# Expert 0 takes its weights from the dead buffers last, an earlier spread of a row, a ring unit loaded in two transfers

### What does this kernel compute?

```python
def moe_ffn(h, w_router, b_router, w_e1, b_e1, w_e2, b_e2):
    logits = h @ w_router + b_router
    top_v, top_i = lax.top_k(logits, TOP_K)          # 4 of 32
    top_w = jax.nn.softmax(top_v, axis=-1)
    ...
    def expert_block(args):                          # xb: the tokens of expert e
        gu = xb @ w_e1[e] + b_e1[e]                  # w_e1[e]: 1024 x 2048
        g, u = jnp.split(gu, 2, axis=-1)
        g = jnp.minimum(g, SWIGLU_LIMIT)
        u = jnp.clip(u, -SWIGLU_LIMIT, SWIGLU_LIMIT)
        act = g * jax.nn.sigmoid(SWIGLU_ALPHA * g) * (u + 1.0)
        out = act @ w_e2[e] + b_e2[e]                # w_e2[e]: 1024 x 1024
        return out * wts.astype(out.dtype)[:, None]

def reference(...):
    ...
    y = moe_ffn(h.reshape(B * S, D), ...)
    x = x + gt2 * rms_norm(y, g_post_ffn[l])         # the product of gt2 and this gain is one row, "g2"
```

### Which lines change?

Expert 0 multiplies k = 2 to 7, which lie in the ring, before k = 0 and 1, which lie in `z_lru` and `z_k`. The load of the ring's ninth expert unit (expert 1, k = 6 and 7) becomes two transfers of 1 MB; each waits for one freed slot instead of both, and the second half's semaphore is the unit's usual one plus a new one for the other. The spread of g2 goes to `z_p` instead of `z_k`; ScalarE issues it in the routing chain, ahead of the softmax, and no longer after the first four experts.

```diff
-        g2_bc = z_k[:, 0:1024]
+        g2_bc = z_p[:, 0:1024]
...
+                        if first and r == 1 and m == E1_CHUNKS - 2:
+
+                            for i, s in enumerate((landed[n % RING], first_half_unit)):
+                                sp.wait_ge(chunk_used, FIRST_USED + AHEAD + 1 + i)
+                                sp.dma_start(ring[:, n % RING + i, :], w_e1[r, m // 2][:, SLOT * i:SLOT * (i + 1)]).then_inc(s, 16)
+                            continue
...
-                    for k in range(KT):
-                        if k == 0:
-                            pe.wait_ge(hsel_done, done + 1)
+                    pe.wait_ge(hsel_done, done + 1)
+                    order = [*range(AHEAD, KT), *range(AHEAD)] if first and r == 0 else [*range(KT)]
+                    for k in order:
                         early = first and r == 0 and k < AHEAD
                         if early:
                             pe.wait_ge(ahead_landed, 16 * 2)
                         elif k % 2 == 0:
                             wait_expert_unit(pe, r, k, turn)
+                        if first and r == 1 and k == KT - 1:
+                            pe.wait_ge(first_half_unit, 16)
                         w = ahead[k] if early else ring[:, expert_slot(r, k), :]
...
                         if not early:
                             mm.then_inc(chunk_used, 1)
+                        elif k == order[-1]:
+                            mm.then_inc(ahead_used, 1)
...
                     dve.wait_ge(chunk_used, turn * (UNROLL * EXPERT_CHUNKS) + (FIRST_USED + r * EXPERT_CHUNKS + E1_CHUNKS))
+                    if first and r == 0:
+                        dve.wait_ge(ahead_used, 1)
...
             u_t_out(1, 1)
+            act.wait_ge(rows_out_2, 16 * 4)
+            act.wait_ge(u_ready, 4)
+            spread(GT2, g2_bc, g2_spread)
             act.wait_ge(top_done, TT)
...
-            def spread_g2():
-                act.wait_ge(rows_out_2, 16 * 4)
-                act.wait_ge(chunk_used, FIRST_USED + AHEAD + 1)
-                spread(GT2, g2_bc, g2_spread)
-
-            more = all_experts(act, experts, between=spread_g2)
+            more = all_experts(act, experts)
```

More of the change, by code:

```diff
@@ L264, in layer @@
         bias_split, ahead_landed = sem("bias_split"), sem("ahead_landed")
+        ahead_used = sem("ahead_used")
+        first_half_unit = sem("first_half_unit")
         y_ps, zero_set = sem("y_ps"), sem("zero_set")
@@ L293, in expert_slot, with all_experts @@
             return (FIRST + r * EXPERT_CHUNKS + m) % RING
-        def all_experts(eng, body, pool=None, between=None):
+        def all_experts(eng, body, pool=None):
             groups = EXPERTS // UNROLL
             body(0, 0, None, first=True)
-            if between is not None:
-                between()
             with eng.Fori(0, groups - 1) as q:
@@ L793, in experts @@
                                 mm = pe.matmul(ps[64 * c:64 * (c + 1), 4 + b, :], hsel[:, k % 4, k // 4, :],
-                                               w[:, b * D + 512 * c:b * D + 512 * (c + 1)], start=False, stop=(k == KT - 1),
+                                               w[:, b * D + 512 * c:b * D + 512 * (c + 1)], start=False, stop=(k == order[-1]),
                                                tile_position=(0, 64 * c))
```

### Where does the old version spend its time?

The page is one execution under the profiler, slowest core; times in us unless marked ns, Lnnn a source line. Parts: engine busy times, 40 slices in busy tenths (PEclk is TensorE's granted clock), DMA queues, the critical chain, the costliest instruction groups (busy, mean ns, idle before and its releaser), DMA issues.

```text
span 1182.6 us, 13917 instructions
## 1 busy us (share of the span) xinstructions
PE 1116.7 (94%) x5479; PEld 495.0 (42%) x5479; DVE 347.0 (29%) x805; ACT 171.9 (15%) x391; POOL 21.1 (2%) x35
## 2 busy tenths in 40 slices
PE   7999999999999999999999999999999999999996
PEld 4788888453333333333333333333333333333332
DVE  2497578342221121121111111111111111111113
ACT  3146752220100000000000000000000000000002
POOL 1012000000000000000000000000000000000000
PEclk9999999999999999999999999999999999999999
DMA  9999944859999999999999999999999999999993
GB/s 332 377 377 353 384 152 178 299 188 412 427 430 426 426 429 427 428 428 430 427 428 430 427 427 430 428 427 430 428 427 430 429 427 429 430 427 428 430 428 163
DMA packets 65700, 462.23 MB, mean 391 GB/s; under 512 B 5450, under 2 KB 30466, under 8 KB 40965
## 3 DMA queue, kind: packets, MB, share of 16 engines
q1 hardware_dynamic: 62704, 456.16, 93.5%
q10 hardware_dynamic: 2965, 5.64, 1.4%
HBM read 460.72 MB, written 1.06 MB: 391 GB/s over the span
## 4 chain that ended last, share of the span: by engine, by line
PE 58%; DMA 36%; SPq 2%; DVE 2%; ACT 1%; issue 1%; DVEq 0%; ACTq 0%
DMA ring<-in_w_e 35%; PE ps L793 20%; PE ps L821 12%; PE ps L537 9%; PE ps L760 3%; PE ps L722 3%; PE ps L657 2%; PE ps L779 2%; SPq L323 1%; PE ps L473 1%; DMA ring<-in_w_in 1%; PE ps L753 1%; PE ps L810 1%; PE ps L806 1%; PE ps L535 1%
## 5 line engine op out<-in xcount | busy, mean ns | idle before, releaser
L793 PE MATMUL ps<-ring,z_attn 128*64 128x512 f32 x2032 | 453.0, 596 | 41.5 <-DMA ring<-in_w_e 41.5
L793 PEld LDWEIGHTS ps<-ring,z_attn 128*64 128x64 f32 x2032 | 139.2, 137 | 352.9 <-issue 266.9
L821 PE MATMUL ps<-ring,z_q 128*64 128x512 f32 x1024 | 226.8, 595 | 3.7 <-DVE z_q L1356 1.6
L821 PEld LDWEIGHTS ps<-ring,z_q 128*64 128x64 f32 x1024 | 82.1, 137 | 126.3 <-issue 120.1
L1680 ACT ACTIVATE z_attn<-z_attn 128x512 f32<-128x512 f32 x32 | 20.2, 630 | 769.3 <-DVE z_attn L1347 769.3
L537 PE MATMUL ps<-z_h,ring 128*128 128x256 f32 x544 | 120.3, 380 | 0.2 <-ACT z_c L1539 0.2
L537 PEld LDWEIGHTS ps<-z_h,ring 128*128 128x128 f32 x544 | 102.5, 190 | 15.4 <-issue 1.4
L1347 DVE TENSOR_SCALAR z_attn<-ps 128x512 f32<-128x512 f32 x32 | 22.1, 692 | 284.1 <-PE ps L793 284.1
L1359 DVE COPY z_q<-ps 128x512 f32<-128x512 f32 x32 | 22.1, 692 | 208.4 <-PE ps L821 208.4
L1342 DVE TENSOR_SCALAR z_q<-slot_no,rank,route_w 128x128 f32<-128x128 f32 x64 | 19.3, 344 | 182.4 <-PE ps L793 182.4
L760 PE MATMUL ps<-z_q 64*128 64x512 f32 x264 | 65.6, 615 | 0.8 <-DVE z_q L1359 0.8
(11 more groups left out here) (251 smaller groups left out, 652.4 us busy)
## 6 DMA issues: line engine op xcount, KB each, us to landing
ring<-in_w_e SPq DMA_DIRECT2D x191, 2048.0 KB, 32.9
ring<-in_w_in SPq DMA_DIRECT2D x18, 1024.0 KB, 12.1
ring<-in_w_ada SPq DMA_DIRECT2D x16, 1024.0 KB, 12.6
ring<-in_w_ada SPq DMA_DIRECT2D x16, 512.0 KB, 10.9
ring<-in_w_in SPq DMA_DIRECT2D x8, 512.0 KB, 12.4
ring<-in_w_out SPq DMA_DIRECT2D x4, 1024.0 KB, 17.2
z_attn<-in_x ACTq DMA_DIRECT2D x1, 1024.0 KB, 5.0
z_gate<-in_x ACTq DMA_DIRECT2D x1, 1024.0 KB, 4.8
```

The costliest lines, as they stand in the source:

```text
L793: mm = pe.matmul(ps[64 * c:64 * (c + 1), 4 + b, :], hsel[:, k % 4, k // 4, :], w[:, b * D + 512 * c:b * D + 512 * (c + 1)], start=False, s ...
L821: mm = pe.matmul(ps[64 * c:64 * (c + 1), 6, :], act_t[:, k % 4, k // 4, :], w[:, (k % 2) * D + 512 * c:(k % 2) * D + 512 * (c + 1)], start ...
```

### How fast was the old version?

| | before |
|---|---|
| time, median of 3 runs | 1183.74 us |
| the profiled execution, its own time | 1184.32 us |
| its span in the profile | 1182.6 us |
| TensorE matmul busy | 1116.7 us (94%) |
| VectorE busy | 347.0 us (29%) |
| ScalarE busy | 171.9 us (15%) |
| moved by DMA | 462.23 MB, mean 391 GB/s |
| DMA rate in slices 5 to 10 of 40 (29.6 us each) | 384, 152, 178, 299, 188, 412 GB/s |
| DMA rate in slices 11 to 39 | 426 to 430 GB/s |
| TensorE idle before L793, for ring weights | 41.5 us in all |

### What was expected?

The DMA stream, its bytes plus its holes, was taken to end the kernel: reorder and split 0, g2's spread out of the busy stream 1.3 us, so 1183.7 - 1.3 = 1182.4 us, range 1181.2 to 1183.5.

### Did it help?

Run time stayed within half a per cent, down by 0.17%.

The kernel after the change took 1181.70 us (median of 20 runs, 1180.79 to 1183.29), the kernel before beside it 1183.73 us (20 runs, 1182.74 to 1184.99). The ratio is 0.9983, 95% interval 0.9976 to 0.9990: 2.0 us faster, between 1.2 and 2.8. Busy times of the engines are as they were (TensorE matmul 1116.7 us in both).

A forecast was written before the change was run, and what follows sets the result against it.

The forecast's parts named there:

- 3.2% of 40 us = 1.3 us: Busy weight stream: the spread of g2 took this share of it and moves into the hole, 1.3 us faster.
- the step of the forecast that says why: Expert 0's first matrix frees three units only; the fourth waits for half the second matrix, 276.5 us, bytes at 278.5.
- Sum for the reorder and the split: 0: Ring refills at expert 0: ninth unit some 5 us sooner, but the 5 us reappear as a hole before 278.5 us.
- the dip at 277 to 278 us: DMA queue before the fourth refill: 279 GB/s, taken to show the kernel before already reaches that release with its queue dry.
- two us between a freed slot and the first bytes: Ring refills: slots free near 261 us, two us before bytes flow; the same two us added to 276.5 gives 278.5.
- a routing chain held up by ScalarE's extra issue: Routing before expert 0: exponentials held up, expert 0 over 3 us late, 1186.5 us; chance of slower 0.03.

### Why was the prediction right, and what it mis-sized?

The kernel's experts are bound by one stream of 2 MB weight loads (units) at 426 to 430 GB/s. Just ahead of it the stream stands still from about 248 us until the first expert (expert 0) frees ring slots for the ninth unit. The change lets that slot come free sooner and takes a 0.5 MB spread of a row (g2) out of the busy stream. The forecast was 1182.4 us, 1.3 less than 1183.7; measured was 1181.7, 2.0 less (interval 1.2 to 2.8).

- **The main cause of the gain is the spread of g2.** Moved alone into the routing chain, where the ring's loads run out, it made the kernel 1.2 us faster (1182.66 beside 1183.88, ratio 0.9986, interval 0.9977 to 0.9995). The forecast, 3.2% of 40 us = 1.3 us, read from the queue's share of the DMA engines, holds: in the stream of weight units the gain appears at exactly the one unit that the spread had gone beside. That unit took 6.05 us in the kernel before, 4.90 with the spread moved alone and 4.91 in the full change. The Trainium skill, "DMA: Bandwidth & Descriptors", section "Issuing engines are not separate DMA queues", states that DMAs of several issuing engines end up on the same 16 DMA engines and interleave; this case agrees, as 0.52 MB issued by ScalarE held back a load issued from the SP queue by those 1.15 us.
- **The earlier ninth unit buys little, and the step of the forecast that says why holds:** the next refill waits for the first half of expert 0's second matrix, and TensorE gets there no sooner. The ninth unit's bytes came 5.8 us sooner, and a second hole opened from 273 to 277 us. With the new order and the split alone, the kernel took 1183.27 us beside 1183.88 (interval 0.9985 to 1.0003). With the ninth unit made 8.6 us later than in the full change, only 2.0 us of it reached the end. With 3.1 us of small matmuls put ahead of the second matrix in the kernel before, 2.3 us reached the end (1186.14 us, interval 1.3 to 3.6 us).
- **The step that was mis-sized is "Sum for the reorder and the split: 0".** By single profiles it is 0.4 to 0.8 us. The load that waits for the second matrix, the twelfth unit, was issued at 276.66 us in the kernel before and at 276.67 with order and split alone, so the release did not move. From there to the end of the bytes of the unit behind it took 12.59 us in the kernel before and 13.03 with the spread moved alone, and 12.21 to 12.24 in the full change, with order and split alone, and with the 3.1 us of small matmuls. The forecast read the dip at 277 to 278 us of the kernel before, 279 GB/s, as a queue already dry and waiting for the release. It was a handover: the eleventh unit's last bytes landed at 278.19 us, 1.5 us after the twelfth was issued. From 276 to 280 us 1.25 MB moved there, where 4 us at 428 GB/s would be 1.71, so 1.1 us was lost; but never fewer than 8.7 of the 16 DMA engines were busy (mean of each 0.2 us). The eleventh unit's sixteen completion records ran from 277.21 to 278.19 us, and 277.64 is where the twelfth unit's first packets start with order and split alone. So the release and the end of the eleventh unit fell together. That the overlap of the two loads is what costs the 0.4 to 0.8 us fits all five kernels, but it is argued and not isolated. It also fits why 3.1 us of stall made the unit behind the twelfth only 2.7 us late, counted from expert 0's first matmul.
- **A second size was off and cancelled.** The forecast put two us between a freed slot and the first bytes. In the kernel after, the first half unit was issued at 255.34 us and its first packet started at 256.30; in the kernel before, 261.10 and 262.06. With the 0.1 to 0.2 us from the slot's release to the issue it is about 1.1 us, not 2. The same figure stood on both sides, so the sum did not feel it; but it is what made the kernel before look as if the release came last. The Trainium skill, "DMA: Bandwidth & Descriptors", section "Latency and other measured facts", has about 600 ns to the first byte for DMAs issued from SP or ScalarE. This case agrees if one counts from the end of the issue, which took 0.33 us: 0.63 us in both kernels, 0.96 us from its start.
- **The forecast's rival, a routing chain held up by ScalarE's extra issue, did not come about:** the exponentials waited the same 0.97 us for the same release, before and after. Its price, 1186.5 us, does not follow from its terms either: 3 us late on the forecast 1182.4 us gives 1185.4, and on the 1183.7 us of the kernel before 1186.7.

The two parts measured alone, 1.2 and 0.6 us, add to 1.8; the full change gave 2.0 in another set of runs. Their intervals reach from 0.6 to 2.7 us for g2 and from 0.4 slower to 1.8 faster for the order and the split, so the times alone do not size the second part, and whether anything else lies in the remainder stays open. Of the 3.5 us between the two profiled spans, 0.6 is an earlier end of the mixer and 1.15 a faster last unit. Neither was isolated; both scatter over the profiles of other kernels too.

### What carries over to other kernels?

Where a stream of loads sets the end, follow the refills past the one that a change advances: a release that comes sooner is worth only what the next release that does not move leaves of it, here 0.4 to 0.8 us out of 5.8. A small transfer inside the busy stream cost its full time here, 1.2 us for 0.5 MB, and was had back by moving it to a hole that exists. And a dip in the rate is not a dry queue: look at it in steps small enough to tell a pause of all engines from a tail of a few. Where the effect is smaller than the scatter between profiles, measure it from an event inside the same profile.

### What did the runs show of the hardware?

- A 2 MB load does not end on all DMA engines at once: the eleventh unit's sixteen completion records were 0.98 us apart from first to last in the kernel before, and 2.9 us in the kernel after. In the kernel before, the handover from the eleventh to the twelfth unit lost 1.1 us of transfer between 276 and 280 us, though the twelfth had been issued 1.5 us before the last byte of the eleventh landed.
- In six profiles the first packet on an idle queue started 0.96 to 0.98 us after the start of the issue of its load, which took 0.33 us.
- The very last unit moved against the unit ten places ahead of it by 0.5 to 1.15 us from profile to profile (the full change: 2.36 us sooner at the 181st unit, 3.51 at the last), as much as either part of this change is worth. One profile of each kernel would have given 3.5 us for a change of 2.0.
- After the restart at 256 us, the stream with the unit in two halves ran at 377 to 393 GB/s from 258 to 268 us, and not at 428. Why stays open. It cost nothing, since a hole followed.
